# Differential attention: the head's output normalized in place, feature by feature, instead of transposed to tokens and back

## The chip, the cores and the metric

The kernel runs on all 8 cores of one Trainium2 chip. Each core computes one batch element of its own; the cores exchange nothing. The metric is the device time of the slowest core in microseconds (us).

## What is computed

The reference is two layers of a mixer with a feed-forward block. For each layer, with x of 2048 tokens by 1024 features per batch element:

```
h    = rms_norm(x); proj = h @ w_in
mix  = concat(gmlp(..), ssd(..), pool(..), diff_attn(..))     # 4 x 256 features
x    = x + mix @ w_out
h    = rms_norm(x); x = x + (silu(h @ w_gate) * (h @ w_up)) @ w_down
```

The change touches the differential attention alone: 4 heads, values of 64 features, two maps of queries and keys of 32 features each.

```
q, k = rms_norm(q), rms_norm(k)                    # over 32 features
s    = q k^T * 32**-0.5 + alibi + causal           # maps c = 0, 1
p    = softmax(s)
o    = (p[0] - lam * p[1]) @ v                     # 64 features per head
o    = rms_norm(o, subln_w) * (1 - lam_init)       # over the 64 features
```

## The kernel before

Activations are kept feature-major in SBUF: `hT` and `mixT` hold 128 features on the partitions and 2048 tokens along the free axis, in eight chunks each. `mixT[:, 6:8, :]` receives the attention's 256 features. Every instruction is recorded by a small planner (`Prog`), which derives the waits from what each instruction reads and writes. Two engines that touch the same PSUM bank are ordered by it, also when both only read. Each engine runs its instructions in the order in which they were recorded. All operations of one kind have one line in the profile, that of the helper (197 a product, 201 a transpose, 212 an activation, 215 an elementwise operation of two tensors, 221 with a scalar, 230 a copy on ScalarE, 231 a copy elsewhere, 240 a reciprocal).

The attention stage begins with the projection of queries and keys into `qT2` and `kT2` (a product chain, then square, a product that sums, logarithm, exponential and two scalings for each of 16 slabs), then that of the values: for each of 16 token blocks eight products and one copy, by ScalarE and VectorE in turn, into `vaug`, where each head has its 64 value columns and a column of ones.

Then the loop (lines 843 to 944). Its units run over 8 slabs of 256 queries, 4 heads, and the key blocks of 128; head 0 skips key blocks that its slope makes negligible. A unit is one score product of 128 keys by 512 columns (two maps of 256 queries), with a second product that adds the mask on the diagonal, one exponential on ScalarE into `PT`, and one product with the values and the ones, which adds up in PSUM bank 2 or 3: 64 rows of outputs and, from the ones, row 64 with the sums of the softmax. Scores are issued two units ahead of the exponential. After a head's last unit the 65 rows are copied to one of two tiles `oTs`, by ScalarE for even heads and by VectorE for odd ones.

Three units later (`deferred`) the head's tile is transposed to token-major: four transposes of the outputs and four of the row of sums, in float32 (`emit_oT_transposes`). After the fourth head, `epilogue_a` runs twice, for each 128 queries: reciprocal of eight sums per token, the scalings by VectorE, the addition and the power -0.5 by GpSimd, and the norm over 64 features; six units later `epilogue_b` transposes the result back to features and ScalarE copies it into `mixT`. When all units are done, the deferred items are worked off, and the output projection follows on TensorE.

Of the kernel before, what the change touches and what calls it, by code (L numbers as in the profile page):

```python
# [244 lines left out]
NT = 16  # L245
# [4 lines left out]
EPS = 1e-6  # L250
# [5 lines left out]
CP_N1W, CP_N2W, CP_CONVW, CP_CONVB, CP_DCOL, CP_SSMNW, CP_PSCALE, CP_QNW, CP_KNW, CP_BS = 0, 8, 16, 40, 46, 48, 50, 52, 53, 54  # L256
NCOLP = 58
# [59 lines left out]
def build(nlayers=2, dbg=(), stop=None):  # L317
# [29 lines left out]
    P = Prog(nc, sem)  # L347
# [3 lines left out]
    mixT = sb("mixT", [128, 8, L], BF16)  # L351
# [139 lines left out]
    def layer(li, pre_normed=False):  # L491
# [293 lines left out]
        vflat = bm.alloc([128, NT, 324], BF16)  # L785
        vaug = vflat[:, :, 0:260].rearrange("p t (h e) -> p t h e", h=4)
# [5 lines left out]
        o0 = bm.alloc([128, 256], F32)  # L792
        o1 = bm.alloc([128, 256], F32)
        onbs = [bm.alloc([128, 256], BF16) for _ in range(2)]
        lt = bm.alloc([128, 32], F32)
# [4 lines left out]
        rc = small[:, 8:16]  # L800
        nr1 = small[:, 16:20]
        ss4 = small[:, 20:24]
        rs4 = small[:, 24:28]
# [8 lines left out]
        P.memset('pool', vflat[:, :, 260:324], 0.0)  # L812
        P.memset('pool', vaug[:, :, :, 64:65], 1.0)
# [26 lines left out]
        psSum = pst[:, 4:8, :].rearrange("p a b -> p (a b)").bitcast(F32)  # L840
# [37 lines left out]
        def emit_oT_transposes(qs, h):  # L878
            ot = oTs[(qs * 4 + h) % 2]
            for c in range(2):  # L880
                for j in range(2):
                    cols = slice(c * 256 + j * 128, c * 256 + (j + 1) * 128)
                    P.transpose(psA[:, 4 + j, (c * 4 + h) * 64:(c * 4 + h + 1) * 64], ot[0:64, cols], identf[0:64, 0:64])
                    P.transpose(psSum[:, j * 8 + c * 4 + h:j * 8 + c * 4 + h + 1], ot[64:65, cols], identf[64:65, 64:65])

        def epilogue_a(qb):
            j = qb % 2
            onb = onbs[j]
            P.recip(rc, psSum[:, j * 8:(j + 1) * 8])
            P.ts('dve', nr1, rc[:, 4:8], neglam, None, op0=ALU.mult)  # L890
            P.tt('dve', h4(o0), h4(psA[:, 4 + j, 0:256]), rc[:, 0:4].unsqueeze(2).to_broadcast([128, 4, 64]), ALU.mult)
            P.tt('dve', h4(o1), h4(psA[:, 4 + j, 256:512]), nr1.unsqueeze(2).to_broadcast([128, 4, 64]), ALU.mult)
            P.tt('pool', o0, o0, o1, ALU.add)
            P.tt('dve', o1, o0, o0, ALU.mult)
            P.rsum(ss4, h4(o1))
            P.ts('dve', ss4, ss4, 1.0 / 64, EPS, op0=ALU.mult, op1=ALU.add)
            P.tt('pool', rs4, ss4, neghalf[:, 0:1].to_broadcast([128, 4]), ALU.pow)
            P.tt('dve', h4(o1), h4(o0), rs4.unsqueeze(2).to_broadcast([128, 4, 64]), ALU.mult)
            P.stt(onb, o1, 1.0 - lam_init, rowp[:, RP_SUBLN:RP_SUBLN + 256], ALU.mult, ALU.mult)

        def epilogue_b(qb):
            ql = slice(qb * 128, (qb + 1) * 128)
            j = qb % 2
            ts0 = j * 2
            for jj in range(2):
                P.transpose(pst[:, ts0 + jj, :], onbs[j][:, jj * 128:(jj + 1) * 128], identb[:])
            P.copy('act', mixT[:, 6:8, ql], pst[:, ts0:ts0 + 2, :])
# [174 lines left out]
def host_pack(inputs):  # L1082
# [4 lines left out]
    for l in range(2):  # L1087
# [51 lines left out]
```

How the kernel before makes its waits and increments, by code:

```python
        def run(engname, e):  # L157
            for waits, thunk, tok in plan[engname]:
                if thunk is None:
                    for s, v in waits:
                        e.wait_ge(semh[s], v)
                    continue
                for s, v in waits[:-1]:
                    e.wait_ge(semh[s], v)
                ins = thunk(e)
                if waits:
                    s, v = waits[-1]
                    ins._wait_ge(semh[s], v)
                if tok is None:
                    pass
                elif tok[0].startswith('d_'):
                    ins.then_inc(semh[tok[0]], 16)
                else:
                    ins.then_inc(semh[tok[0]], 1)
```

## Time and profile before

| | us |
|---|---|
| the profiled execution | 2693.1 |
| span of its cores | 2687.8 to 2690.7 |
| timed runs | 2693.99 and 2852.33, median 2773.16 |
| busy in the span: TensorE, VectorE, ScalarE, GpSimd | 2125.7, 989.4, 874.1, 285.9 |

Busy time is that of the slowest core over its whole span. It is an average over stages with different limits; the stage that the change touches is read by itself, from windows of the trace.

### The profile page before, as it was taken

To read this page: it belongs to the slowest core of one execution; us is meant where nothing else is said; L and a number is where in the kernel's file an instruction comes from. 1 tells how busy PE (TensorE), PEld (TensorE's weight loads), DVE (VectorE), ACT (ScalarE), POOL (GpSimd) and SP (SyncE) were. 2 spreads that over 40 slices of the span, in tenths; PEclk is the share of its full clock that TensorE was granted. 3 is DMA by queue.
4 is the path that set the end of the run, shared out by engine and by line. 5 is a ranking of instruction groups with operands and counts; after the bars stand their busy time and mean duration, and the time that the engine had idled before them with its cause. 6 is when DMAs were issued, how large, how long until landed. Compare 5 with 4: busy or idle time off the path is not lost.

```text
span 2690.4 us, 26084 instructions; the slowest of 8 cores (2687.8 to 2690.7 us)
## 1 busy us (share of the span) xinstructions
PE 2125.7 (79%) x9656; PEld 941.3 (35%) x9828; DVE 989.4 (37%) x1912; ACT 874.1 (32%) x1512; POOL 285.9 (11%) x428
## 2 busy tenths in 40 slices
PE   4556755877879999999965486478778799999997
PEld 3222243433323344444312234343323334444443
DVE  2542055322114443334465403642221344333445
ACT  3322344446761211111142234354567231111111
POOL 0340032011000000000015102301110000000000
PEclk7777976878889999999977698696888899999999
DMA  6011020200000632312200302011000062213203
GB/s 153 9 17 16 1 24 0 32 0 1 0 1 6 95 48 38 41 16 24 26 0 1 32 0 24 1 17 15 1 1 0 1 94 32 36 28 48 24 1 125
DMA packets 56655, 69.19 MB, mean 26 GB/s; under 512 B 5456, under 2 KB 46416, under 8 KB 56528
## 3 DMA queue, kind: packets, MB, share of 16 engines
q0 software_dynamic: 51200, 49.63, 14.9%
q1 hardware_dynamic: 5328, 17.88, 2.1%
q8 instruction: 77, 1.26, 0.2%
q14 instruction: 50, 0.41, 0.1%
HBM read 108.75 MB, written 8.39 MB: 44 GB/s over the span
## 4 chain that ended last, share of the span: by engine, by line
PE 69%; DVE 13%; ACT 8%; POOL 4%; issue 4%; DMA 2%; another core or an unknown queue 0%; ACTq 0%; DVEq 0%; POOLq 0%; SPq 0%
PE psA L197 62%; ACT s_arena L212 6%; DVE s_arena L215 5%; PE psA L201 3%; DVE s_arena L225 3%; POOL s_arena L215 3%; PE pst L201 2%; PE pst L197 2%; ACT s_arena L230 1%; DMA s_arena<-x 1%; POOL s_small L215 1%; DVE s_xT L215 1%; DVE s_hT L225 1%; DMA out<-s_arena 1%; DVE s_small L237 0%
## 5 line engine op out<-in xcount | busy, mean ns | idle before, releaser
L197 PE MATMUL psA<-s_hT,s_arena 128*128 128x512 bf16 x3644 | 838.4, 386 | 8.3 <-ACT s_arena L212 4.6
L197 PE MATMUL psA<-s_arena 128*128 128x512 bf16 (+3 forms) x1632 | 402.9, 364 | 277.7 <-POOL s_arena L215 130.2
L197 PEld LDWEIGHTS psA<-s_hT,s_arena 128*128 128x128 bf16 x3712 | 368.6, 99 | 452.5 <-issue 28.3
L212 ACT ACTIVATE s_arena<-psA 128x512 bf16<-128x512 f32 (+1 forms) x354 | 210.2, 594 | 951.4 <-PE psA L197 891.0
L197 PE MATMUL psA<-s_mixT,s_arena 128*128 128x512 bf16 x1875 | 447.1, 385 | 16.5 <-DVE s_xT L215 12.7
L215 DVE TENSOR_TENSOR s_xT<-s_xT,psA 128x512 f32<-128x512 f32 x448 | 304.0, 687 | 120.2 <-PE psA L197 114.1
L197 PEld LDWEIGHTS psA<-s_arena 128*128 128x128 bf16 (+1 forms) x1662 | 128.4, 111 | 540.4 <-ACT s_arena L212 188.6
L215 DVE TENSOR_TENSOR s_mixT<-s_arena,psA 128x512 bf16<-128x512 bf16 x176 | 121.1, 688 | 478.5 <-PE psA L197 472.9
L197 PEld LDWEIGHTS psA<-s_mixT,s_arena 128*128 128x128 bf16 x1920 | 165.8, 98 | 288.0 <-DVE s_xT L215 125.1
L212 ACT ACTIVATE s_arena<-psA,s_cF 128x512 bf16<-128x512 f32 x352 | 229.3, 692 | 53.9 <-PE psA L197 53.4
L215 POOL TENSOR_TENSOR s_arena<-s_arena 128x256 f32<-128x256 f32 (+2 forms) x160 | 119.3, 746 | 777.5 <-DVE s_arena L215 700.8
L231 DVE COPY s_arena<-psA 65x512 f32<-65x512 f32 (+2 forms) x50 | 33.5, 670 | 381.0 <-PE psA L197 364.4
L212 ACT ACTIVATE s_arena<-pst,s_cF 128x512 bf16<-128x512 f32 x174 | 120.4, 692 | 45.8 <-PE pst L197 45.8
L201 PE MATMUL psA<-s_cF,s_arena 64*128 64x64 f32 (+1 forms) x384 | 106.3, 337 | 34.8 <-DMA s_arena<-x 31.7
L197 PE MATMUL psA<-s_arena,s_onesb 128*128 128x512 bf16 x133 | 61.6, 486 | 89.3 <-ACT s_arena L212 84.8
L197 PE MATMUL psA<-s_arena,s_hT 128*128 128x256 bf16 (+2 forms) x760 | 125.8, 321 | 4.0 <-DVE s_arena L225 2.9
L212 ACT ACTIVATE s_arena<-s_arena 128x512 f32<-128x512 f32 (+2 forms) x150 | 92.2, 615 | 105.9 <-DVE s_arena L215 71.4
L212 ACT ACTIVATE s_arena<-s_xT 128x512 bf16<-128x512 f32 x128 | 73.3, 622 | 129.5 <-PE psA L197 117.3
L225 DVE SCALAR_TENSOR_TENSOR s_hT<-s_xT,s_colp,s_arena 128x512 bf16<-128x512 f32 x128 | 86.2, 745 | 74.0 <-ACT s_arena L212 74.0
L201 PE MATMUL pst<-s_identb,s_arena 128*128 128x128 bf16 x256 | 39.8, 273 | 90.3 <-DVE s_arena L225 68.9
L201 PEld LDWEIGHTS psA<-s_cF,s_arena 64*128 64x128 f32 (+1 forms) x384 | 62.7, 171 | 65.2 <-issue 39.9
L197 PEld LDWEIGHTS psA<-s_arena,s_hT 128*128 128x128 bf16 x768 | 65.0, 112 | 50.2 <-issue 36.2
(82 smaller groups left out, 1263.2 us busy)
## 6 DMA issues: line engine op xcount, KB each, us to landing
s_arena<-ffn_w_gate POOLq DMA_DIRECT2D x10, 1024.0 KB, 12.8
s_arena<-ffn_w_up POOLq DMA_DIRECT2D x10, 1024.0 KB, 16.8
s_arena<-ffn_w_down POOLq DMA_DIRECT2D x10, 1024.0 KB, 10.4
s_arena<-x SPq DMA_DIRECT2D x16, 512.0 KB, 4.5
s_arena<-w_in POOLq DMA_DIRECT2D x8, 1024.0 KB, 12.2
out<-s_arena SPq DMA_DIRECT2D x16, 512.0 KB, 2.8
s_arena<-w_out POOLq DMA_DIRECT2D x4, 1024.0 KB, 11.1
s_arena<-w_in POOLq DMA_DIRECT2D x4, 512.0 KB, 13.7
```

Source lines behind the costliest of these rows:

```text
L197: return self.op('pe', lambda e: e.matmul(out, lhsT, rhs, start=start, stop=stop, **kw), reads=[lhsT, rhs], writes=[out])
L201: return self.op('pe', lambda e: e.transpose(out, in_, ident), reads=[in_, ident], writes=[out])
L212: return self.op('act', lambda e: e.activation(out, in_, func, **kw), reads=rd, writes=[out])
L215: return self.op(eng, lambda e: e.tensor_tensor(out, in0, in1, op), reads=[in0, in1], writes=[out])
L225: return self.op('dve', lambda e: e.scalar_tensor_tensor(out, in0, scalar, in1, op0, op1), reads=[in0, scalar, in1], writes=[out])
L230: return self.op(eng, lambda e: e.copy(out, in_), reads=[in_], writes=[out])
L231: return self.op(eng, lambda e: e.tensor_copy(out, in_), reads=[in_], writes=[out])
```

## The change

The output of a head stays feature-major. The values are laid out anew: for each pair of heads 192 columns with the first head's 64 values, a block of 64 in which columns 0 and 32 are ones and the rest zero, and the second head's 64 values. A window of 128 columns then gives, for an even head, outputs on partitions 0 to 63 and the sums on partition 64; for an odd head, outputs on partitions 64 to 127 and the sums on partition 32. Therefore the copy of the values is split in four per block, the tile is set to zero first, and the copy to `oTs` takes 128 rows.

Where the transposes were, `normalize_head` takes the reciprocal of the row of sums (one partition, 512 columns), multiplies its second half by minus lambda, spreads the row over 64 partitions by a float32 product with a row of ones into PSUM bank 4, multiplies and adds. After an odd head, when 128 features are there, it squares, sums over the 64 features of each head by a product with a block-diagonal matrix of ones into bank 5, takes logarithm and exponential for the power -0.5, and writes `mixT` directly.

```diff
-        P.memset('pool', vflat[:, :, 260:324], 0.0)
-        P.memset('pool', vaug[:, :, :, 64:65], 1.0)
+        P.memset('pool', vflat, 0.0)
+        for kc_ in range(2):
+            P.memset('pool', vf3[:, :, 192 * kc_ + 64:192 * kc_ + 65], 1.0)
+            P.memset('pool', vf3[:, :, 192 * kc_ + 96:192 * kc_ + 97], 1.0)
+        P.memset('pool', bd64b, 0.0)
+        P.memset('pool', bd64b[0:64, 0:64], 1.0)
+        P.memset('pool', bd64b[64:128, 64:128], 1.0)
+        P.ts('dve', sublncol, colp[:, CP_SUBLN:CP_SUBLN + 1], 1.0 - lam_init, None, op0=ALU.mult)
...
-            P.copy('act' if t % 2 else 'dve', vaug[:, t, :, 0:64], psA[:, b, 0:256].rearrange("p (h d) -> p h d", h=4))
+            for kc_ in range(2):
+                for hh_ in range(2):
+                    c0 = 192 * kc_ + 128 * hh_
+                    hsrc = (2 * kc_ + hh_) * 64
+                    P.copy('act' if (t + hh_) % 2 else 'dve', vf3[:, t, c0:c0 + 64], psA[:, b, hsrc:hsrc + 64])
...
-            P.mm(psA[:, ob, :], vflat[:, kb, h * 65:h * 65 + 128], PT[b], start=first, stop=last)
+            w0 = 192 * kc + 64 * hh
+            P.mm(psA[:, ob, :], vf3[:, kb, w0:w0 + 128], PT[b], start=first, stop=last)
             if last:
                 ot = oTs[(qs * 4 + h) % 2]
-                P.copy('dve' if h % 2 else 'act', ot[0:65, :], psA[0:65, ob, :])
+                P.copy('dve' if h % 2 else 'act', ot, psA[:, ob, :])
...
+        def normalize_head(qs, h):
+            kc, hh = h // 2, h % 2
             ot = oTs[(qs * 4 + h) % 2]
+            R = slice(64 * hh, 64 * hh + 64)
+            ps_ = 64 if hh == 0 else 32
+            row = ot[ps_:ps_ + 1, :]
+            P.recip(row, row)
+            P.ts('dve', ot[ps_:ps_ + 1, 256:512], ot[ps_:ps_ + 1, 256:512], neglam[ps_:ps_ + 1, :], None, op0=ALU.mult)
+            P.mm(psA[R, 4, :], Uf[ps_:ps_ + 1, ps_:ps_ + 64], row, start=True, stop=True)
+            P.tt('dve', ot[R, :], ot[R, :], psA[R, 4, :], ALU.mult)
+            P.tt('dve', oh[R, :], ot[R, 0:256], ot[R, 256:512], ALU.add)
+            if hh == 1:
+                sl = slice(qs * 256, (qs + 1) * 256)
+                P.act(sqp, oh, AF.Square)
+                P.mm(psA[:, 5, 0:256], bd64b, sqp, start=True, stop=True)
+                P.act(rsp, psA[:, 5, 0:256], AF.Ln, scale=1.0 / 64, bias=EPS)
+                P.act(rsp, rsp, AF.Exp, scale=-0.5)
+                P.stt(mixT[:, 6 + kc, sl], oh, sublncol, rsp, ALU.mult, ALU.mult)
...
         def fire(item):
             _, kind, args = item
-            if kind == 'T':
-                qs_, h_ = args
-                emit_oT_transposes(qs_, h_)
-                if h_ == 3:
-                    epilogue_a(2 * qs_)
-                    epilogue_a(2 * qs_ + 1)
-                    deferred.append([6, 'E', 2 * qs_])
-                    deferred.append([6, 'E', 2 * qs_ + 1])
-            else:
-                epilogue_b(args)
+            normalize_head(*args)
```

## Rows read from the trace of the kernel before

**Rows 1.** Windows of layer 0: length; busy us (count) by engine; clock, DMA, GB/s.
```profile
449.20:497.50 48.30, 37.12 (x144) 13.52 (x145) 22.84 (x39) 28.82 (x49) 1.81 (x3) 0.92 0.00 1
497.50:511.60 14.10, 14.10 (x129) 12.47 (x129) 4.92 (x11) 3.85 (x9) 0.46 (x1) 1.00 0.49 76
512.30:796.60 284.30, 229.22 (x863) 90.32 (x861) 50.98 (x141) 174.68 (x293) 25.09 (x29) 0.81 0.03 4
796.60:810.20 13.60, 2.64 (x13) 1.61 (x14) 6.51 (x19) 0.37 (x1) 3.48 (x4) 0.57 0.00 0
```

**Rows 2.** Timeline of ScalarE in the loop: start, us, operation; first and eighth exponential.
```profile
724.29 0.68 ACT L212 ACTIVATE s_arena<-pst,s_cF 128x512 bf16<-128x512 f32 x1
...
728.31 1.28 ACT L212 ACTIVATE s_arena<-psA,s_cF 128x512 bf16<-128x512 f32 x2
```

**Rows 3.** Timeline around an even head's end; in brackets idle time and its releaser.
```profile
736.51 0.58 ACT L230 COPY s_arena<-psA 65x512 f32<-65x512 f32 x1 [0.48 <-PE psA L197]
...
737.96 0.38 PE L197 MATMUL pst<-s_arena 128*128 128x512 bf16 x1
...
741.35 0.69 ACT L212 ACTIVATE s_arena<-psA,s_cF 128x512 bf16<-128x512 f32 x1 [1.38 <-PE psA L197]
...
742.21 0.69 ACT L212 ACTIVATE s_arena<-pst,s_cF 128x512 bf16<-128x512 f32 x1 [0.17 <-PE pst L197]
```

**Rows 4.** Groups of VectorE by form: count, busy us, mean ns, idle before.
```profile
L231 DVE COPY s_arena<-psA 65x512 f32<-65x512 f32 x32 | 22.0, 686 | 362.8 <-PE psA L197 362.8
...
L215 DVE TENSOR_TENSOR s_arena<-s_arena 128x256 f32<-128x256 f32 x32 | 13.6, 425 | 29.0 <-POOL s_arena L215 29.0
...
L240 DVE RECIPROCAL s_small<-pst 128x8 f32<-128x8 f32 x32 | 6.5, 203 | 46.4 <-PE pst L201 46.4
...
L231 DVE COPY s_arena<-psA 128x64 f32<-128x64 f32 x2 | 0.5, 225 | 1.6 <-PE psA L197 1.6
...
L221 DVE TENSOR_SCALAR s_small<-s_small 128x1 f32<-128x1 f32 x2 | 0.3, 153 | 0.1
```

**Rows 5.** Timeline of the SSM scan and norm: float products, square, sum, logarithm, exponential.
```profile
361.00 2.02 PE L197 MATMUL psA<-s_cF,s_arena 128*128 128x128 f32 x8
...
371.91 0.63 ACT L212 ACTIVATE s_arena<-s_arena 128x512 bf16<-128x512 f32 x1 [1.42 <-DVE s_arena L215]
...
372.60 0.61 PE L197 MATMUL psA<-s_arena,s_onesb 128*128 128x512 bf16 x1 [3.46 <-ACT s_arena L212]
...
373.30 0.60 ACT L212 ACTIVATE s_arena<-psA 128x512 f32<-128x512 f32 x1 [0.76 <-PE psA L197]
...
373.93 0.63 ACT L212 ACTIVATE s_arena<-s_arena 128x512 f32<-128x512 f32 x1
```

**Rows 6.** Timeline: the two epilogues of one slab, and the first of the next.
```profile
708.78 0.68 ACT L212 ACTIVATE s_arena<-pst,s_cF 128x512 bf16<-128x512 f32 x1
...
711.00 0.37 ACT L230 COPY s_mixT<-pst 128x256 bf16<-128x256 bf16 x1 [1.54 <-PE pst L201]
...
716.22 0.37 ACT L230 COPY s_mixT<-pst 128x256 bf16<-128x256 bf16 x1 [4.85 <-PE pst L201]
...
756.81 0.37 ACT L230 COPY s_mixT<-pst 128x256 bf16<-128x256 bf16 x1 [1.54 <-PE pst L201]
```

**Rows 7.** Group by form: the float products of the SSM scan.
```profile
L197 PE MATMUL psA<-s_cF,s_arena 128*128 128x128 f32 x256 | 55.1, 384 | 0.0
```

**Rows 8.** Groups by form of ScalarE and GpSimd.
```profile
L212 ACT ACT_TABLE_LOAD x13 | 16.7, 1283 | 13.6 <-PE psA L197 9.6 <-DVE s_arena L225 3.7
...
L234 POOL MEMSET s_arena<- 128x1024 bf16 x2 | 1.9, 951 | 16.4 <-DVE s_mixT L225 16.4
...
L212 ACT ACTIVATE s_arena<-psA 128x64 f32<-128x64 f32 x2 | 0.4, 224 | 4.8 <-PE psA L197 4.8
```

**Rows 9.** Timeline: the last exponential and the first output projection of layer 0.
```profile
795.89 0.68 ACT L212 ACTIVATE s_arena<-psA,s_cF 128x512 bf16<-128x512 f32 x1
...
810.30 30.36 PE L197 MATMUL psA<-s_mixT,s_arena 128*128 128x512 bf16 x128
```

More of the change, by code:

```diff
@@ L254 @@
 NEGV = -30000.0
-CP_N1W, CP_N2W, CP_CONVW, CP_CONVB, CP_DCOL, CP_SSMNW, CP_PSCALE, CP_QNW, CP_KNW, CP_BS = 0, 8, 16, 40, 46, 48, 50, 52, 53, 54
-NCOLP = 58
+CP_N1W, CP_N2W, CP_CONVW, CP_CONVB, CP_DCOL, CP_SSMNW, CP_PSCALE, CP_QNW, CP_KNW, CP_BS, CP_SUBLN = 0, 8, 16, 40, 46, 48, 50, 52, 53, 54, 58
+NCOLP = 59
 RP_GMNW, RP_DTB, RP_ALOG, RP_LQ1, RP_LK1, RP_LQ2, RP_LK2, RP_SUBLN = 0, 256, 260, 264, 296, 328, 360, 392
@@ L784, in layer @@
         kT2 = bm.alloc([128, 2, 2, L], BF16)
-        vflat = bm.alloc([128, NT, 324], BF16)
-        vaug = vflat[:, :, 0:260].rearrange("p t (h e) -> p t h e", h=4)
+        vflat = bm.alloc([128, NT * 384], BF16)
+        vf3 = vflat.rearrange("p (t c) -> p t c", c=384)
         PT = [bm.alloc([128, 512], BF16) for _ in range(3)]
@@ L791, in layer @@
         rsq = oTs[1]
[L792 to L795, printed above, removed]
+        oh = bm.alloc([128, 256], F32)
+        sqp = bm.alloc([128, 256], BF16)
+        rsp = bm.alloc([128, 256], F32)
+        bd64b = bm.alloc([128, 128], BF16)
+        lt = rsp[:, 0:32]
         s1 = small[:, 0:1]
@@ L799, in layer @@
         qnws = small[:, 4:6]
[L800 to L803, printed above, removed]
+        sublncol = small[:, 8:9]
         P.tt('dve', lt, rowp[:, RP_LQ1:RP_LQ1 + 32], rowp[:, RP_LK1:RP_LK1 + 32], ALU.mult)
@@ L834, in layer @@
                 P.mm(psA[:, b, 0:256], hT[:, dc, t * 128:(t + 1) * 128], pD2[:, dc, :], start=(dc == 0), stop=(dc == 7))
-            P.copy('act' if t % 2 else 'dve', vaug[:, t, :, 0:64], psA[:, b, 0:256].rearrange("p (h d) -> p h d", h=4))
+            for kc_ in range(2):
[3 more added lines that the diff above has]
+                    P.copy('act' if (t + hh_) % 2 else 'dve', vf3[:, t, c0:c0 + 64], psA[:, b, hsrc:hsrc + 64])
         pO = [load_piece(0, w_out_d[li][:, 0:512].rearrange("(c p) n -> p c n", p=128), 512),
               load_piece(1, w_out_d[li][:, 512:1024].rearrange("(c p) n -> p c n", p=128), 512)]
-        psSum = pst[:, 4:8, :].rearrange("p a b -> p (a b)").bitcast(F32)
         S3 = pst[:, 8:16, :].rearrange("p a b -> p (a b)").bitcast(F32)
@@ L878, in emit_oT_transposes @@
-        def emit_oT_transposes(qs, h):
+                P.copy('dve' if h % 2 else 'act', ot, psA[:, ob, :])
+        def normalize_head(qs, h):
+            kc, hh = h // 2, h % 2
             ot = oTs[(qs * 4 + h) % 2]
[L880 to L907, printed above, removed]
+            R = slice(64 * hh, 64 * hh + 64)
[3 more added lines that the diff above has]
+            P.ts('dve', ot[ps_:ps_ + 1, 256:512], ot[ps_:ps_ + 1, 256:512], neglam[ps_:ps_ + 1, :], None, op0=ALU.mult)
@@ L1098, in host_pack @@
         colp[l, :, CP_BS:CP_BS + 4] = f('gm_bs')[l].T
+        colp[l, :, CP_SUBLN] = f('da_subln_w')[l][p % 64]
         rowp[l, 0, RP_GMNW:RP_GMNW + 256] = f('gm_norm_w')[l].reshape(256)
```

## The prediction

> **What bounds the kernel now.** The sum is made against the profiled execution: 2693.1 us, of which its slowest core's span is 2690.7. Two timed runs are shown, 2693.99 and 2852.33 us; their median, 2773.16, is the middle of two times and the time of no run, so I hold to the execution that has a trace. I read the stretches first [rows 1]. Per layer the change touches three: the projection of the values (14.1 us), the attention loop (284.3 us) and its drain, in which the last head is finished before the output projection starts (13.6 us). The second layer's stretches are alike, so I work out one and double it.
>
> In the loop ScalarE is busy 174.7 us and TensorE 229.2 of 284.3: neither is full. An undisturbed run of exponentials starts one every 0.574 us ((728.31 - 724.29) / 7) [rows 2]; TensorE keeps up at its higher clock. A layer has 263 units (the loop's 293 ScalarE instructions [rows 1] less 16 head copies and 14 copies into mixT), so 263 x 0.574 = 151.0 us is the floor and 133.3 us are gaps. Three kinds stand in the trace:
> - After the last unit of an even head ScalarE waits 0.48 us for the last product and copies it, 0.58 us [rows 3]. 16 x 1.06 = 17 us; the change keeps this. Odd heads are copied by VectorE, 0.69 us [rows 4].
> - When a head's eight transposes run, ScalarE starves: 1.38 us at 741.35, and then 0.17 before each of three exponentials, because TensorE has fallen to its lower clock (a 512-column product takes 0.38 us at the higher one [rows 3] and 0.61 after idle [rows 5]).
> - Once per query slab the two epilogues, a ping-pong of VectorE and GpSimd, hold TensorE at its next transposes: from the end of the exponential at 708.78 to the end of the copy at 716.22 ScalarE does no exponential for 7.1 us [rows 6].
>
> One slab as a check: from 711.00 to 756.81 [rows 6] lie 45.8 us for 49 units; 49 x 0.574 = 28.1, so 17.7 us of gaps, 2.1 of them copies. Without the copies the loop loses 133.3 - 17 = 116.3 us.
>
> **What the change removes.** All 512 float transposes of both layers, the 64 bf16 ones, both epilogues with GpSimd's additions and powers, and ScalarE's copies into mixT. So the transposing and epilogue gaps go entirely. What is late next is the new normalization, since it runs in line: it is called three units after a head ends, and at that point it puts a TensorE product into the queue that waits for VectorE, and, on odd heads, a ScalarE square that waits for both. Behind the product stand the next scores (two units are prepared, no more); behind the square stand all further exponentials.
>
> **The two new durations.** Call the reciprocal of one 512-wide row R and the one-row float product M.
> - R: the trace has only reciprocals of 8 elements, 203 ns [rows 4]. VectorE's copies from PSUM are 225 ns for 64 elements and 686 for 512, which is 159 ns + 1.03 ns each. Eight elements should then take 167; the reciprocal is 36 ns over that, 5.5 ns an element in all: 0.16 + 512 x 5.5 ns = 3.0 us. Lower end: the 36 ns are a fixed cost and it runs like a copy, 0.69 us. Upper end: the one-element operation at 153 ns is its base, then (203 - 153) / 7 = 7.1 ns and 3.8 us; all 203 ns proportional is excluded by that same one-element row. I take 3.0, from the rows with the same source. That one partition is used instead of 128 saves nothing, since 65 x 512 and 128 x 512 rows cost alike.
> - The Trainium skill, "VectorE: DVE Perf Modes", section "Walkthrough: the 8-slice pipeline in each mode", says that the reciprocal is an iterated divide with a repeat count of 8, on an engine of 0.96 GHz; my estimate from it is 8.3 ns an element, 4.4 us, which would make the total below about 2887 instead of 2797. The row leans that way but not so far: it should then show 225 ns for 8 elements, not 203.
> - M: the trace has no such product. Lower end: one pass of a bf16 512-column product, 0.38. Upper: a float product of 128 columns is two records (256 for 128 products [rows 7]), and four of them take 2.02 us with their weight loads [rows 5], 0.5 each; four times that for 512 columns is 2.0. I take two cold records of 0.61 and a weight load, M = 1.3, as TensorE has been waiting before it.
>
> The other steps: VectorE's row times lambda on one partition, 256 wide, 0.35 (between 153 ns for one and 425 for 256 elements [rows 4]); the product with the broadcast, 0.69; the sum, 0.43; square, logarithm and exponential of 256 columns, 0.42, 0.39, 0.42. The last three come from the same chain in the SSM norm, 0.63, 0.60, 0.63 for 512 columns [rows 5], less 256 x 0.84 ns (ScalarE takes 224 ns for 64 columns [rows 8]). Handoffs are 0.03 (logarithm to exponential) to 0.1 there. The three functions already alternate in the norms without table loads: there are 14 loads in the whole run, 13 of them on this line [rows 8], and none among the loop's 293 ScalarE instructions, counted above.
>
> **Even heads.** Let c be the end of the copy. The float product can start at c + 0.03 + R + 0.02 + 0.35 + 0.06 = c + R + 0.46 = c + 3.46. TensorE is ready for it at c + 2.0 (three exponentials and a product after the copy), so it waits 1.5 us. Two exponentials are prepared; the one after would start at c + 2.77 and now does at c + R + 0.46 + M + 0.45. Loss R + M - 1.86 = 2.44 us, against some 1.4 before.
>
> **Odd heads.** From the copy's end c: R, 0.35, M, 0.69, 0.43, square 0.42, product 0.34, 0.39, 0.42, with 0.3 us of handoffs, then the next exponential at c + R + M + 3.33; undisturbed it would be at c + 0.43. Loss R + M + 2.90 = 7.2 us, and it comes twice a slab where the epilogue came once.
>
> **Clock.** The loop's granted clock is 0.81 now [rows 1], a mix of 1.2 and 2.4 GHz; the gaps in which TensorE idles stay. A cold unit starts 0.85 us after the one before, 0.28 over 0.574. I count four after each odd chain and some two after an even one: 3 us a slab (2 to 5); of the old gaps some 2 were of this kind.
>
> **Sum of the loop, one layer.** 16 x 2.44 + 15 x 7.2 + 8 x 3 = 39 + 108 + 24 = 171 us (the last odd head is in the drain), against 116.3: +54.7. Drain: now from the last exponential's start at 795.89 to the output projection at 810.30, 14.4 us [rows 9]; after, the copy ends at 0.69 + 0.48 + 0.69 = 1.86, then R + M + 2.47 until TensorE is free, 8.6: -5.8.
>
> **The values' copies.** One copy per block becomes four of 64 columns, alternating between ScalarE and VectorE. The kernel's bookkeeping orders two engines that read one PSUM bank, so the four go one after another: 4 x (0.225 [rows 4, 8] + 0.05) = 1.1 us a block, against 14.1 / 16 = 0.88 us of TensorE. It becomes the bound: 16 x 0.22 = +3.5 us (0 if handoffs were nothing, +7 if they are 0.1 us). GpSimd's memset of 6144 columns is 6 x 0.95 = 5.7 us [rows 8], with the small ones 7, behind the query and key projections (48.3 us before the values [rows 1]); without that cover it would be 7 us a layer. Setup on VectorE is one small operation.
>
> **Total.** 54.7 - 5.8 + 3.5 = 52.4 a layer, 104 us for two: 2693.1 + 104 = 2797; I put 2800.
>
> **Rivals.**
> - The reciprocal is as fast as a copy (R = 0.69): on the other side. TensorE then never waits on even heads, loss M - 0.32 = 1.0; odd heads lose 4.9; 16 + 73 + 20 = 109 against 116.3. With the drain at -8.1 and the values at +3.5 a layer wins 12 us: 2669, and 2607 with M at 0.38 as well. The point from which it decides: each 0.1 us of R is 64 x 0.1 = 6.4 us (half that below 1.54); no change at R = 1.25, 2% at R = 2.2. Against it are the 36 ns that 8 elements take over a copy; for it, that this excess may be fixed.
> - The reciprocal is dearer: at 3.8 us, 2797 + 51 = 2848, and with M at 2.0 as well 2893. By the skill's count, as above, 2887.
> - M is wrong: 2.0 gives +45 (2842), 0.38 gives -59 (2738). The Trainium skill, "FP8 and Floating Point Precision", section "TensorE Precision Notes", counts four passes through the array for a true float product; at 0.61 + 3 x 0.425 my estimate from it is 1.9 us and 2835, near the upper end, and no row here separates passes from weight loads.
> - Logarithm and exponential reload ScalarE's tables: 32 pairs x 2 x 1.28 = 82 us more, 2879. Against it: the query and key norms alternate square, logarithm and exponential with no load.
> - The change not doing what it says: the transposes do go, whatever else; what may fail is only that their place on the path is empty.
>
> **How the numbers follow.** Two per cent, 54 us, is about what a measurement of this kernel can tell from no change. Chances: the chain with R between 2.2 and 3.5, 0.62; dearer reciprocal or product (2840 to 2890), 0.15; cheap reciprocal (2607 to 2700), 0.12; a middle R of 1.3 to 2.2 or a cheap product (2700 to 2747), 0.09; tables, 0.02. Leaving out the cheap end and a rest above 2890, the range is 2705 to 2890. Slower 0.76; same 0.18, from the middle and the upper part of the cheap case; faster 0.06, the cheap case with a cheap product.
>
> **What would show it.** In the changed trace: reciprocals 1 x 512 near 3 us; TensorE waiting on VectorE before the float product about 1.5 us on even heads and 2.6 on odd ones; ScalarE idle some 5 us before each of 32 squares; drain near 8.6 us; values stretch 17 to 18 us; loops near 339 us; no new table loads. The prediction is wrong if reciprocals are under 2.2 us, or if exponentials run on beneath the odd chain.

## The result, and the profile after

The changed kernel takes 1.0671 of the time of the kernel before (95% interval 1.0657 to 1.0684); their medians are 2919.3 and 2694.9 us. The ratio, unlike the medians, leaves out runs in which half of the chip ran slower. The profiled execution took 2875.15 us, where the prediction's sum said 2797: 182 us more than before and not 104. First the stretches of layer 0, columns as in [rows 1]: queries and keys, values, loop, drain.

```profile
449.20:500.00 50.80, 37.83 (x145) 13.67 (x146) 27.03 (x41) 30.04 (x50) 6.83 (x9) 0.90 0.00 0
500.00:517.20 17.20, 15.56 (x135) 12.94 (x134) 7.84 (x34) 7.11 (x34) 1.27 (x2) 1.00 0.50 63
517.20:894.70 377.50, 259.49 (x660) 68.61 (x660) 166.22 (x155) 190.72 (x325) 0.00 (x0) 0.71 0.02 3
894.70:903.40 8.70, 2.38 (x4) 0.41 (x5) 5.49 (x5) 0.45 (x2) 0.00 (x0) 0.80 0.00 0
```

The loop went from 284.3 to 377.5 us [rows 1], values (first product to first exponential) from 14.7 to 17.2, the drain (end of the last exponential to the output projection) from 13.6 to 8.7. VectorE's work in the loop trebled (50.98 to 166.22 us), TensorE does fewer operations (863 to 660), ScalarE a few more (293 to 325), and none of the three is full. From the start of the first to that of the last exponential the two loops take 376.8 and 374.1 us, before 283.5 and 282.2: 185 us, all of the loss and a little more. So the waits are to be read. An odd head's end, as a timeline (start, us, operation; in brackets the idle time ahead and its releaser):

```profile
804.51 0.69 DVE L231 COPY s_arena<-psA 128x512 f32<-128x512 f32 x1 [6.28 <-PE psA L197]
...
805.24 3.34 DVE L240 RECIPROCAL s_arena<-s_arena 1x512 f32<-1x512 f32 x1
808.61 0.34 DVE L221 TENSOR_SCALAR s_arena<-s_arena,s_small 1x256 f32<-1x256 f32 x1
809.01 1.07 PE L197 MATMUL psA<-s_arena,s_cF 1*64 1x512 f32 x2 [2.80 <-DVE s_arena L221]
810.12 0.69 DVE L215 TENSOR_TENSOR s_arena<-s_arena,psA 64x512 f32<-64x512 f32 x1 [1.16 <-PE psA L197]
810.84 0.42 DVE L215 TENSOR_TENSOR s_arena<-s_arena 64x256 f32<-64x256 f32 x1
811.30 0.42 ACT L212 ACTIVATE s_arena<-s_arena 128x256 bf16<-128x256 f32 x1 [5.53 <-DVE s_arena L215]
...
812.94 0.67 ACT L212 ACTIVATE s_arena<-psA,s_cF 128x512 bf16<-128x512 f32 x1
```

The copy ends at 805.20; undisturbed the next exponential would start 0.43 us later, here it starts at 812.94, 7.31 us late. Each instruction starts within 0.1 us of the end of the one above it (the rows left out at the end are the square's product, logarithm and exponential): one chain over three engines, and ScalarE stands in it for 5.53 us although all exponentials after the square have nothing to do with it. An even head:

```profile
821.72 3.34 DVE L240 RECIPROCAL s_arena<-s_arena 1x512 f32<-1x512 f32 x1 [8.17 <-ACT s_arena L230]
...
825.50 1.96 PE L197 MATMUL psA<-s_arena,s_cF 1*64 1x512 f32 x2 [1.62 <-DVE s_arena L221]
827.39 1.03 PE L197 MATMUL psA<-s_arena 128*128 128x512 bf16 x2
...
828.10 0.69 ACT L212 ACTIVATE s_arena<-psA,s_cF 128x512 bf16<-128x512 f32 x1 [3.51 <-PE psA L197]
...
828.95 0.69 ACT L212 ACTIVATE s_arena<-pst,s_cF 128x512 bf16<-128x512 f32 x1 [0.17 <-PE pst L197]
829.81 0.69 ACT L212 ACTIVATE s_arena<-psA,s_cF 128x512 bf16<-128x512 f32 x1 [0.17 <-PE psA L197]
```

The float product waits 1.62 us for the row, runs 1.96 us where the odd head's ran 1.07, and the next scores stand behind it; two exponentials were prepared, and ScalarE waits 3.51 us for the third. The last two rows, 0.86 us apart and not 0.574, are units at the lower clock. The granted clock in windows around the two float products is 1.00 (2.4 GHz) in the odd head's and 0.50 (1.2 GHz) in the even head's; from 828.0 to 830.5 it is 0.50 as well:

```profile
809.00:810.10 1.10, 1.07 (x2) 0.19 (x2) 0.00 (x0) 0.00 (x0) 0.00 (x0) 1.00 0.00 0
825.50:827.50 2.00, 2.00 (x3) 0.39 (x4) 0.00 (x1) 0.00 (x0) 0.00 (x0) 0.50 0.00 0
```

The groups of these operations, over both layers (count, busy us, mean ns, idle ahead):

```profile
L240 DVE RECIPROCAL s_arena<-s_arena 1x512 f32<-1x512 f32 x64 | 214.0, 3343 | 131.9 <-ACT s_arena L230 130.7
...
L197 PE MATMUL psA<-s_arena,s_cF 1*64 1x512 f32 x128 | 100.4, 876 | 140.4 <-DVE s_arena L221 140.4
...
L212 ACT ACT_TABLE_LOAD x13 | 16.7, 1283 | 12.1 <-PE psA L197 8.0 <-DVE s_arena L225 3.9
...
L212 ACT ACTIVATE s_arena<-s_arena 128x256 bf16<-128x256 f32 x32 | 13.3, 416 | 208.3 <-DVE s_arena L215 208.3
```

TensorE waits 140.4 us for the rows, and ScalarE 208.3 us ahead of the 32 squares (6.5 each), all of it on VectorE.

### The profile page after: what moved, and what is told of

It is laid out like the page before. It is cut to its first block, busy times and chain, and to the rows that moved or that the text cites. A ratio compares the mean times of both kernels' runs of the same rounds, so it can differ in the third digit from the quotient of the medians.

```text
span 2873.6 us, 25488 instructions; the slowest of 8 cores (2868.9 to 2873.6 us)
## 1 busy us (share of the span) xinstructions
PE 2205.9 (77%) x9412; PEld 897.6 (31%) x9412; DVE 1232.2 (43%) x1962; ACT 912.6 (32%) x1624; POOL 239.0 (8%) x376
## 3 DMA queue, kind: packets, MB, share of 16 engines
q0 software_dynamic: 51200, 49.63, 13.6%
## 4 chain that ended last, share of the span: by engine, by line
PE 65%; DVE 19%; ACT 9%; issue 3%; POOL 2%; DMA 2%; ACTq 0%; DVEq 0%; SPq 0%; POOLq 0%
PE psA L197 62%; DVE s_arena L240 7%; ACT s_arena L212 7%; DVE s_arena L215 5%; DVE s_arena L225 3%; POOL s_arena L215 2%; ACT s_arena L230 2%; PE pst L197 1%; DMA s_arena<-x 1%; DVE s_arena L231 1%; PE psA L201 1%; DVE s_arena L221 1%; DVE s_xT L215 1%; DVE s_hT L225 0%; DMA out<-s_arena 0%
## 5 line engine op out<-in xcount | busy, mean ns | idle before, releaser
L197 PE MATMUL psA<-s_arena 128*128 128x512 bf16 (+4 forms) x1694 | 460.6, 398 | 347.0 <-POOL s_arena L215 130.0
L212 ACT ACTIVATE s_arena<-psA 128x512 bf16<-128x512 f32 (+2 forms) x386 | 222.4, 576 | 970.4 <-PE psA L197 911.8
L197 PEld LDWEIGHTS psA<-s_arena 128*128 128x128 bf16 (+1 forms) x1694 | 142.2, 117 | 711.0 <-ACT s_arena L212 314.6
L240 DVE RECIPROCAL s_arena<-s_arena 1x512 f32<-1x512 f32 x64 | 214.0, 3343 | 131.9 <-ACT s_arena L230 130.7
L212 ACT ACTIVATE s_arena<-s_arena 128x512 f32<-128x512 f32 (+4 forms) x214 | 118.8, 555 | 315.1 <-DVE s_arena L215 278.8
L197 PE MATMUL psA<-s_arena,s_cF 1*64 1x512 f32 (+1 forms) x136 | 103.2, 851 | 149.2 <-DVE s_arena L221 140.4
L215 DVE TENSOR_TENSOR s_arena<-s_arena,psA 64x512 f32<-64x512 f32 (+2 forms) x128 | 87.8, 686 | 153.3 <-PE psA L197 106.3
L197 PE MATMUL psA<-s_arena,s_hT 128*128 128x512 bf16 (+2 forms) x768 | 128.2, 323 | 2.9 <-DVE s_arena L225 2.9
L215 POOL TENSOR_TENSOR s_arena<-s_arena 128x256 f32<-128x256 f32 (+2 forms) x128 | 95.6, 747 | 284.1 <-DVE s_arena L215 207.8
L231 DVE COPY s_arena<-psA 128x512 f32<-128x512 f32 (+1 forms) x50 | 33.6, 672 | 146.2 <-PE psA L197 129.6
```

Source lines behind the costliest of these rows:

```text
L197: return self.op('pe', lambda e: e.matmul(out, lhsT, rhs, start=start, stop=stop, **kw), reads=[lhsT, rhs], writes=[out])
L212: return self.op('act', lambda e: e.activation(out, in_, func, **kw), reads=rd, writes=[out])
L215: return self.op(eng, lambda e: e.tensor_tensor(out, in0, in1, op), reads=[in0, in1], writes=[out])
L231: return self.op(eng, lambda e: e.tensor_copy(out, in_), reads=[in_], writes=[out])
L240: return self.op('dve', lambda e: e.reciprocal(out, in_), reads=[in_], writes=[out])
```

## The experiments

My theory: the loss is the chain in line, with the one-row reciprocal at its head, because it is queued three units after its head, in front of scores on TensorE and of exponentials on ScalarE. The rivals: the float product and the clock carry it; the added work costs the same wherever it stands. Sizes are read from the loops, since the kernel before itself differs by about a per cent from chip to chip: from the first exponential to the end of the last, for each layer the median of the eight cores, both layers added. That is 567.1 us before and 752.3 us after the change, 185 us more. The row of windows shown for a kernel is layer 0 on the core of its profile, columns as above. Ratios are to the kernel before, measured beside it.

**Without the reciprocal.**

```diff
-            P.recip(row, row)
+            P.ts('dve', row, row, 0.0, 1e-8, op0=ALU.mult, op1=ALU.add)
```

> Leaves out the reciprocal: an operation of the same place and shape (1x512, in place) writes a constant into the row, so the output is not normalized by the sums. Chain theory: the row operation falls from 3.34 us to some 0.65 us (twice the 0.34 of the 1x256 product). The odd heads save all of that, 2.7 us, the even heads only down to the 1.54 us at which the product stops waiting, 1.8 us: 32 x 4.5 = 144 us, so 2731 us where the kernel after takes 2875 and the one before 2694 (ratio 1.014). Rival, the float32 product and the clock carry the loss: the row operation is hidden behind the three units, under 30 us are saved, 2845 us or more (1.056).

```profile
512.07:806.30 294.23, 237.36 (x660) 62.98 (x660) 75.55 (x155) 187.86 (x325) 0.00 (x0) 0.76 0.02 4
```

Ratio 0.9937 (0.99 to 0.9974): with no reciprocal the change would cost nothing. The loops are 181 us shorter, against 144 expected; the core shown is the slowest, and on two others the loops, 285 and 283 us, are within 1.3 us of those before the change. The stand-in took 0.42 us, so by the expectation's reckoning the odd heads save 2.9 and the even ones 1.8, 151 in all. Some 20 of the rest lie in the float product: its records fall from 876 to 730 ns, and the mean from its start to VectorE's multiplication from 1.61 to 1.29 us, as more products run at the higher clock. The last 10 us I put down to the units' clock.

```profile
L197 PE MATMUL psA<-s_arena,s_cF 1*64 1x512 f32 x128 | 82.6, 730 | 6.2 <-DVE s_arena L221 6.2
```

TensorE's wait for the row is nearly gone (140.4 to 6.2 us). The rival, that the three units hide the reciprocal, is out.

**Three reciprocals.**

```diff
             P.recip(row, row)
+            P.recip(row, row)
+            P.recip(row, row)
```

> The reciprocal of the row is taken three times in place (the same value comes out). Chain theory: nothing hides the two added ones, 64 x 2 x 3.34 = 428 us, 3300 us (ratio to the kernel before 1.226). Rival, part of the reciprocal runs beside other work, as the even heads' share might: 32 x 6.7 = 214 us, 3090 us (1.147).

The profiled span is 3340.1 us, 466 over the 2873.6 of the changed kernel; by the median of the eight cores, 3325.8 and 2871.3, it is 455. Nothing hides the added ones (428 us). The rest is the float product: from its start to VectorE's multiplication every one of the 64 heads now takes 2.00 us, the value at the lower clock, where the mean was 1.61 (64 x 0.39 = 25 us).

**A bf16 row for the product.**

```diff
-            P.ts('dve', ot[ps_:ps_ + 1, 256:512], ..., neglam[ps_:ps_ + 1, :], None, op0=ALU.mult)
-            P.mm(psA[R, 4, :], Uf[ps_:ps_ + 1, ps_:ps_ + 64], row, start=True, stop=True)
+            rowb = rsp.bitcast(BF16)[ps_:ps_ + 1, :]
+            P.ts('dve', rowb[:, 0:256], row[:, 0:256], 1.0, None, op0=ALU.mult)
+            P.ts('dve', rowb[:, 256:512], row[:, 256:512], neglam[ps_:ps_ + 1, :], None, op0=ALU.mult)
+            P.mm(psA[R, 4, :], bd64b[ps_:ps_ + 1, ...], rowb, start=True, stop=True)
```

> The broadcasting product takes a bf16 copy of the row, so it makes one pass and not four; VectorE pays one more 1x256 operation of 0.34 us in the chain. Chain theory: M falls from a mean of 1.6 us to some 0.45, less 0.34 for the added operation: 64 x 0.8 = 51 us, 2824 us (ratio 1.048). Rival, the product's length is hidden or unimportant: 22 us slower from the added operation, 2897 us (1.075). Rival, the float32 product is the main cost: more than 100 us, under 2775 (1.03).

```profile
514.81:858.10 343.29, 217.45 (x629) 62.11 (x629) 172.50 (x186) 189.63 (x325) 0.00 (x0) 0.74 0.02 3
...
L197 PE MATMUL psA<-s_arena 1*64 1x512 bf16 x64 | 32.5, 508 | 153.0 <-DVE s_arena L221 153.0
```

Ratio 1.0431 (1.0382 to 1.048); the loops are 61 us shorter (32 and 28), against 51 expected. From the product's start to VectorE's multiplication passes a mean of 0.55 us where it was 1.61. So the product is a real term, about 2.4% of the time, and the smaller one: the loss of 6.7% stays for the larger part.

**TensorE kept busy.** Bf16 products into an unused PSUM bank where it waits.

```diff
+            fill(6)
             P.mm(psA[R, 4, :], Uf[ps_:ps_ + 1, ps_:ps_ + 64], row, start=True, stop=True)
 ...
+                fill(6)
                 P.mm(psA[:, 5, 0:256], bd64b, sqp, start=True, stop=True)
+                fill(4)
```

> Adds bf16 products of 512 columns into an unused PSUM bank in the places where TensorE waits: six before each broadcasting product, six before and four after each sum product of an odd head. Clock theory: TensorE stays at its higher clock, the float32 product takes 1.07 and not a mean of 1.6 us (-34 us), and units after a normalization run at 0.57 rather than 0.85 us (some -40 us): 2800 us (ratio 1.039). Rival, the loss is the chain alone and the clock is a bystander: nothing gained, and the added products stand in the way for up to 1 us a head, 2875 to 2930 us (1.067 to 1.088).

```profile
515.25:853.50 338.25, 283.45 (x978) 85.82 (x996) 166.20 (x155) 183.45 (x325) 0.00 (x0) 0.92 0.02 3
```

Ratio 1.0418 (1.0363 to 1.0473); the loops are 76 us shorter with more work on TensorE. The granted clock of the loop rises from 0.71 to 0.92; the time from product to multiplication falls from 1.61 to 1.18 us, 28 us for 64 heads; the other 48 I put down to units that run at the higher clock. The clock is a part of the loss, and it follows from the waits: it came back in the kernel without the reciprocal too (0.76), with nothing added.

**Nine units instead of three.** The same instructions, queued later.

```diff
             if last:
+                for d in [d for d in deferred if (d[2][0] * 4 + d[2][1]) % 2 == (qs * 4 + h) % 2]:
+                    deferred.remove(d)
+                    fire(d)
 ...
-                deferred.append([3, 'T', (pu[0], pu[1])])
+                deferred.append([9, 'T', (pu[0], pu[1])])
```

> Same instructions, only later: normalization is queued nine units after the head's end rather than three (or just ahead of the copy that reuses its buffer). Placement theory: six units more hide 3.44 us. Even heads keep only the product itself (1.6 of 3.6 to 3.7 us), odd heads keep 7.9 - 3.4 = 4.5: 32 x (2.0 + 3.4) = 173 us if every head had nine units to wait; the first two slabs have not, and the odd heads' own chain on ScalarE stays, so some 130 us, 2745 us (ratio 1.019). Rival, the added work costs the same wherever it stands: 2875 us (1.067).

```profile
515.78:830.90 315.12, 232.69 (x660) 63.15 (x660) 166.21 (x155) 188.38 (x325) 0.00 (x0) 0.77 0.02 4
```

Ratio 1.0145 (1.0113 to 1.0177): the loops are 124 us shorter, 130 expected. The counts and VectorE's busy time are those of the changed kernel (660 operations of TensorE, 166.21 us): only the place is another. That the work costs the same wherever it stands is out.

**In four stages.** Reciprocal at once; product, multiplication and sum eight units later; square and its product three after that; logarithm, exponential and last multiplication two after that.

```diff
-                deferred.append([3, 'T', (pu[0], pu[1])])
+                stage_a(pu[0], pu[1])
+                deferred.append([8, 'B', (pu[0], pu[1])])
 ...
+            if h % 2:
+                deferred.append([3, 'C', (qs, h)])
 ...
+            deferred.append([2, 'D', (qs, h)])
```

> Same instructions again, in four stages: reciprocal and product with lambda right behind the copy, the float32 product and the two VectorE operations eight units later, square and sum product three units after that, logarithm, exponential and the last multiplication two units after that. Placement theory: no ScalarE instruction waits for VectorE or TensorE any more; what is left for a slab is four float32 products (0.73 each) and two times 1.2 us of ScalarE, some 5.4 us where the kernel with nine units loses 16 to 28; the first two slabs keep most of theirs. Some 80 us less per layer than with nine units: 2575 us (ratio 0.955). Rival, after the deferral the rest is the work itself and not its waits: 2735 us (1.015).

```profile
513.28:775.90 262.62, 217.99 (x660) 58.50 (x660) 165.70 (x155) 184.36 (x325) 0.00 (x0) 0.84 0.03 4
```

Ratio 0.9756 (0.9724 to 0.9788): the same instructions that made the kernel 6.7% slower make it 2.4% faster, and the loops are 232 us shorter than in the changed kernel. But the theory said 0.955. ScalarE's groups in the last four slabs (618.4 to 775.9) show what I had left out:

```profile
L212 ACT ACTIVATE s_arena<-psA,s_cF 128x512 bf16<-128x512 f32 x124 | 81.2, 694 | 14.1 <-PE psA L197 13.9
L212 ACT ACTIVATE s_arena<-pst,s_cF 128x512 bf16<-128x512 f32 x61 | 42.4, 695 | 7.2 <-PE pst L197 7.2
L212 ACT ACTIVATE s_arena<-s_arena 128x256 bf16<-128x256 f32 (+1 forms) x16 | 6.7, 416 | 7.7 <-DVE s_arena L215 7.2
L230 ACT COPY s_arena<-psA 128x512 f32<-128x512 f32 x8 | 4.7, 585 | 5.1 <-PE psA L197 4.0 <-DVE s_arena L240 1.1
```

21.3 us of waits for scores, which stand behind float products; 7.7 ahead of squares, since on VectorE the multiplication of one head stands behind the 3.34 us of the next; and 5.1 ahead of the even heads' copies. One instance of the first two:

```profile
656.07 3.34 DVE L240 RECIPROCAL s_arena<-s_arena 1x512 f32<-1x512 f32 x1 [0.20 <-ACT s_arena L230]
...
657.07 1.07 PE L197 MATMUL psA<-s_arena,s_cF 1*64 1x512 f32 x2
...
658.56 0.69 ACT L212 ACTIVATE s_arena<-psA,s_cF 128x512 bf16<-128x512 f32 x1 [0.78 <-PE psA L197]
...
661.00 0.42 ACT L212 ACTIVATE s_arena<-s_arena 128x256 bf16<-128x256 f32 x1 [1.75 <-DVE s_arena L215]
```

**Wide ones.** This takes the chain's one-row steps away: 64 columns of ones between the two heads of a pair make the product with the values write each sum to the 64 partitions beside the output.

```diff
-                P.copy('dve' if h % 2 else 'act', ot, psA[:, ob, :])
+                normalize_head(qs, h, ob)
 ...
-            P.recip(row, row)
-            P.ts('dve', ot[ps_:ps_ + 1, 256:512], ...)
-            P.mm(psA[R, 4, :], Uf[ps_:ps_ + 1, ps_:ps_ + 64], row, start=True, stop=True)
-            P.tt('dve', ot[R, :], ot[R, :], psA[R, 4, :], ALU.mult)
-            P.tt('dve', oh[R, :], ot[R, 0:256], ot[R, 256:512], ALU.add)
+            P.recip(rs[R, :], psA[Z, ob, :])
+            P.tt('dve', o[R, :], psA[R, ob, 0:256], rs[R, 0:256], ALU.mult)
+            P.stt(t1_[R, :], psA[R, ob, 256:512], neglam[R, :], rs[R, 256:512], ALU.mult, ALU.mult)
+            P.tt('dve', o[R, :], o[R, :], t1_[R, :], ALU.add)
 ...
+            if pu[4] and pu[1] % 2:
+                deferred.append([9, 'C', (pu[0], pu[1])])
```

> V is stored with 64 columns of ones between the two heads of a pair, so the product with V itself writes the sums to the 64 partitions beside the head's output; the copy out of PSUM, the one-row reciprocal, the product with lambda and the float32 product go, a reciprocal of 64x512 that reads the sums and writes to the output's partitions comes, and VectorE alone does the heads (3.34 + three of 0.42 = 4.6 us a head); one copy per V block as before; square and on in two later stages. Theory: off TensorE and ScalarE the reciprocal costs nothing where a head has 8 units or more (4.6 us), and VectorE sets the first four slabs at 18.4 us: loop 4 x 18.4 + (43 + 37 + 49 + 55 units) x 0.574 = 179, with ScalarE's 16 x 1.2 some 190 us against 283.5 before: 2693 - 2 x 94 = 2505 us (ratio 0.93). Rivals: a reciprocal on 64 partitions costs more than on one, or the PSUM bank that it holds stalls the next products: 2600 us or more (0.965); the reciprocal costs the same wherever it is: 2860 us.

Ratio 0.9221 (0.9178 to 0.9264). In this kernel a pair's buffer is written again in the first slabs before its last multiplication has read it, so there the attention's output is not the reference's; so it is in the variant with logarithms below, built on this one. The kernel next shown queues that multiplication first.

> As the first kernel with wide ones, but a pair's later stages are always queued ahead of the heads that reuse its buffers (the first slabs only); everything that is timed stays. Theory: the same 2505 us (ratio 0.93). Rival, the order of the first slabs mattered for the time: their stages now wait for VectorE earlier, 10 us more per layer, 2525 us (0.937).

```profile
528.93:719.30 190.37, 162.64 (x602) 43.96 (x600) 148.65 (x139) 170.54 (x308) 0.65 (x1) 0.95 0.05 6
...
L240 DVE RECIPROCAL s_arena<-psA 64x512 f32<-64x512 f32 x64 | 214.7, 3355 | 68.2 <-PE psA L197 67.2
```

With that order: 0.9236 (0.9182 to 0.9291), with all of the output computed. The loop is 190.4 us (190 expected; 284.2 before), although the 64 reciprocals cost what they did, 214.7 us: they read PSUM that TensorE has left, and from the fifth slab on nobody on TensorE or ScalarE waits for them. ScalarE in the last four slabs (604 to 719.3), against the rows of the staged kernel:

```profile
604.00:719.30 115.30, 108.56 (x407) 26.96 (x406) 76.96 (x72) 115.05 (x209) 0.00 (x0) 1.00 0.00 1
...
L212 ACT ACTIVATE s_arena<-psA,s_cF 128x512 bf16<-128x512 f32 x124 | 79.9, 708 | 0.0
L212 ACT ACTIVATE s_arena<-pst,s_cF 128x512 bf16<-128x512 f32 x61 | 43.3, 710 | 0.0
L212 ACT ACTIVATE s_arena<-s_arena 128x256 bf16<-128x256 f32 (+1 forms) x16 | 6.7, 416 | 0.3
```

No exponential waits; ScalarE is busy 115.05 of these 115.30 us and bounds them. The loss that is left lies in the first slabs, at VectorE's pace: in the second it is busy 22.90 of 23.40 us, in the third 20.90 of 21.30.

**Two attempts at the first slabs.** The reciprocal there as logarithm and exponential on ScalarE:

```diff
+            if qs < 3:
+                P.act(rs[R, :], psA[Z, ob, :], AF.Ln)
+                P.act(rs[R, :], rs[R, :], AF.Exp, scale=-1.0)
+            else:
                 P.recip(rs[R, :], psA[Z, ob, :])
```

> As the kernel with wide ones, but in the first three slabs, where VectorE is the bound, ScalarE takes the reciprocal as logarithm and exponential (two of about 0.5 us). Theory: these slabs fall from 18.4 to some 8.4, 13 and 17.6 us: 16 us per layer, 2473 us (ratio 0.918). Rival, these slabs are bound by the chain from one head to the next and not by VectorE's time: no difference, 2505 us.

```profile
L212 ACT ACTIVATE s_arena<-s_arena 64x512 f32<-64x512 f32 x12 | 7.5, 628 | 0.4
L212 ACT ACTIVATE s_arena<-psA 64x512 f32<-64x512 f32 x12 | 7.1, 592 | 8.3 <-PE psA L197 8.3
```

Ratio 0.9276 (0.9234 to 0.9317), no gain; the loop is 196.2 us where the kernel that it was built on has 190.8. By the starts of their exponentials the first three slabs take 59.5 us, with VectorE alone 53.5. The rows are ScalarE's from these slabs (527.6 to 587.1). 24 added operations of some 0.6 us are 14 us of its own time, and its logarithms wait 8.3 us for the heads' last products in the queue where the exponentials stand too; its idle time fell by 8 us only, from 18.7 to 10.4. Then more room for the lag, four PSUM banks for the products and normalization in place:

```diff
-            ob = 2 + (qs * 4 + h) % 2
+            ob = Obanks[(qs * 4 + h) % 4]
 ...
-            P.tt('dve', o[R, :], o[R, :], t1_[R, :], ALU.add)
+            P.tt('dve', mixT[R, 6 + h // 2, qs * 256:(qs + 1) * 256], o[R, :], t1_[R, :], ALU.add)
 ...
-                deferred.append([9, 'C', (pu[0], pu[1])])
+                deferred.append([24, 'C', (pu[0], pu[1])])
```

> As that, but the heads' products go round four PSUM banks rather than two, the head's output goes straight into its place in bf16 and is normalized there, and the later stages are queued 24 units after the pair: VectorE may fall three heads behind in the first slabs and catch up in the later ones. Theory: the first four slabs, which lose 4.0, 15.0, 7.0 and 4.0 us to VectorE's 18.4 us a slab, keep little beyond ScalarE's own 2.4 each; some 18 us less per layer, 2470 us (ratio 0.917). Rival, VectorE's lag comes back as a wait of the square or of a bank in the later slabs: no difference, 2505 us.

Ratio 0.9257 (0.9152 to 0.9363), no gain, the loop 192.5 us: the rival. The first slab falls from 8.6 to 4.8 us and the second from 23.4 to 17.8, and the third pays it back (21.3 to 33.6):

```profile
558.90 0.47 DVE L225 SCALAR_TENSOR_TENSOR s_mixT<-s_mixT,s_small,s_arena 128x256 bf16<-128x256 bf16 x1
...
559.41 0.38 ACT L212 ACTIVATE s_arena<-psA 128x256 f32<-128x256 f32 x1 [13.34 <-DVE s_mixT L225]
```

The logarithm of one pair waits 13.34 us for the buffer that the last multiplication of the pair ahead still has to read, and that stands on VectorE behind the heads it is late with. With a second such buffer:

```diff
+            rp = [rsp, oTs[1][:, 256:512]][(h // 2) % 2]
-            P.act(rsp, psA[:, 5, 0:256], AF.Ln, scale=1.0 / 64, bias=EPS)
+            P.act(rp, psA[:, 5, 0:256], AF.Ln, scale=1.0 / 64, bias=EPS)
```

> As the kernel with four banks, with two buffers rather than one for the factor of the root mean square, so that the logarithm of one pair no longer waits for the last multiplication of the pair ahead, which stands on VectorE behind the heads it is late with. Theory: that wait, 13.3 us in the third slab, goes and VectorE's lag is made up in the later slabs: 2 x 13 us, 2465 us (ratio 0.915). Rival, the lag turns into a wait at the next buffer down the line (a bank, the other factor): no difference to two banks, 2490 us (0.924).

Ratio 0.9255 (0.9212 to 0.9299), the loop 187.0 us: 5.5 us a layer less than with one such buffer, 3.5 less than with two banks, and not 13. In the loop (512.5 to 699.4) half of the wait is still there, at the same place: the pair two ahead now holds the buffer, and its last multiplication stands on VectorE behind late heads as before.

```profile
L212 ACT ACTIVATE s_arena<-psA 128x256 f32<-128x256 f32 x15 | 6.2, 414 | 7.3 <-DVE s_mixT L225 7.3
```

The intervals of the versions overlap: 3.5 us a layer are 0.3% of the time, too little to be told by the ratios. The one with two banks is the simplest and, within what the ratios can tell, as fast.

**One copy per block of values.**

```diff
-                    P.copy('act' if (t + hh_) % 2 else 'dve', vf3[:, t, c0:c0 + 64], psA[:, b, hsrc:hsrc + 64])
+            P.copy('act' if t % 2 else 'dve', vf3[:, t, :].rearrange(...)[:, :, 0:3:2, :],
+                   psA[:, b, 0:256].rearrange(...))
```

> Undoes one part: V goes out of PSUM in one strided copy per block, as before the change, and not in four of 128x64. Theory: from the first copy to the first exponential the layer takes what it took before, 2.4 us less than in the kernel after: 2870 us, too little to be told from the time alone and to be read in the stage. Rival, the strided copy is itself dearer than the old one: no difference in the stage.

```profile
497.08 14.19 PE L197 MATMUL psA<-s_arena,s_hT 128*128 128x256 bf16 x128
...
511.79 1.27 ACT L212 ACTIVATE s_arena<-psA,s_cF 128x512 bf16<-128x512 f32 x2
```

In layer 0 the first exponential follows 14.7 us after the first product, as before the change; in the changed kernel that is 17.2 us. The four copies cost 2.4 us there, and the strided one nothing. The products take 14.19 us in all three kernels, and the four copies of a block keep up with them:

```profile
510.75 0.21 ACT L230 CAST s_arena<-psA 128x64 bf16<-128x64 f32 x1 [0.42 <-DVE s_arena L231]
...
512.50 0.21 ACT L230 CAST s_arena<-psA 128x64 bf16<-128x64 f32 x1 [0.42 <-DVE s_arena L231]
```

That is the same place of the round two blocks on: 1.75 us, 0.88 a block, TensorE's own pace. The loss is the lag with which they begin (the first starts at 502.95, when VectorE is done with the keys) and which they can't make up. In layer 1 there is no such loss: the same stretch takes 17.1 us before the change, 15.2 to 17.3 on the cores of the changed kernel and 14.6 to 17.2 here. The time of the single run (2895.91 us) can't show any of it, as expected.

## Why the prediction came out as it did

The direction, the mechanism and the places of the waits held; three sizes were too small, and all in the loop. The sum of the loop was put at +54.7 us a layer, and the trace has +93.3 and +91.8. So the time, 2875, lies in the stated range, but in the part of it that was given to a dearer reciprocal or product (2840 to 2890, chance 0.15), while R itself lies where the main case had it (2.2 to 3.5). The range held; the sum for the main case, 2797, was 78 us short.

- **Formulas of the heads.** Odd: R + M + 2.90 = 3.34 + 1.11 + 2.90 = 7.35, the row says 7.31. Even: the wait before the product was put at 1.5 us and is 1.62; the odd one at 2.6 and is 2.80. Which instruction stands behind which was read rightly from the code and the trace of before.
- **R**, taken as 3.0 from 8 elements, is 3.343 us for 512. 62 x 0.34 = 21 us of the missing 76 (62 heads end in the two loops, two in the drains). Both shapes, 203 ns for 8 and 3343 for 512, give 6.23 ns an element; the copy's slope was the wrong base. The Trainium skill, "VectorE: DVE Perf Modes" ("Walkthrough: the 8-slice pipeline in each mode"), gives the reciprocal a repeat count of 8. My estimate from it, 8.3 ns an element and 4.4 us, was too high: the row says 6.5 ns an element, all included. The rival of a cheap reciprocal was rightly the one on which the sign hung: without it the ratio is 0.9937.
- **M**, taken as 1.3 from two records of 0.61 at the lower clock and a weight load, has two values, 1.1 and 2.0 us from its start to VectorE's multiplication, as the clock stands; in layer 0, 19 of 32 are above 1.4, and the mean of both layers is 1.61. 62 x 0.31 = 19 us. The Trainium skill, "FP8 and Floating Point Precision" ("TensorE Precision Notes"), has four passes for a true float product: the trace's durations agree. Two bf16 products of 512 columns end 0.59 us after the start of the first at the higher clock, one alone 0.38, so they follow at 0.21; at the lower clock the row at 827.39 gives 1.03 less the 0.61 of one alone, 0.42. Four of these, and the tail that one product has beyond its step (0.17 and 0.19), are 1.01 and 1.87, near the rows' 1.07 and 1.96, and my estimate from the page, 1.9, was nearer to the slow value than the one taken. The trace has two records for such a product, so the passes themselves are not seen.

```profile
892.92 0.38 PE L197 MATMUL psA<-s_M,s_identb 128*128 128x512 bf16 x1
893.13 0.59 PE L197 MATMUL psA<-s_arena 128*128 128x512 bf16 x2
```

- **Clock.** Three us a slab were counted; what remains of the 76 after R and M, 36 us, makes it about 5 (24 + 18 us a layer for 8 slabs). That is a remainder, no measurement of its own; filling TensorE's waits gave back 48 us outside the product, of the 84 that this would make. The loop's granted clock fell from 0.81 to 0.71.
- **Drain** -5.8 forecast, -5.0 measured (9.4 us from the last exponential to the output projection; the product was a slow one there), as reasoned. **Values** +3.5 a layer forecast; +2.4 in layer 0 and about -0.6 in layer 1 (17.1 us before, 16.5 by the median of the cores after). The copies were not the bound: a block's four take 0.88 us and not 1.1, so the loss is their lag at the start. And the layers are not alike here, as the prediction had assumed; before the change TensorE's products alone take 16.60 us in layer 1, with a granted clock of 0.85 over the stretch.

```profile
1796.85 16.60 PE L197 MATMUL psA<-s_arena,s_hT 128*128 128x256 bf16 x128 [2.94 <-DVE s_arena L225]
```

- **No table loads**: 13 on that line, as before. **Squares**: ScalarE waits 6.5 us ahead of each and not some 5, by R and M.
- **A slip in the rivals**: 2669 less the 59 us of a cheap product is 2610, not 2607.

The sizes and the experiments fit: in the two loops R is worth 181 us by its removal, M 61, and filling the waits 76. They overlap, and their sum is more than the 185 lost, as a shorter wait lifts the clock as well and 116 us a layer of old gaps went at the same time. What was not tried is a reciprocal on fewer elements per partition in this layout (the kernel before did 8, in 203 ns, because it had transposed).

## What to carry to other kernels

Count a chain between engines by where its instructions stand in the queues, not by its work: the same instructions gave 1.067, 1.0145 and 0.9756 at three places, and an instruction of an engine that sets the pace must not be queued before its operands are there. Before an operation goes to one partition, ask how long its free dimension is; VectorE's reciprocal costs 3.34 us for 512 elements whether 1 or 64 partitions hold them, so where a product that runs anyway can write the sums to all those partitions, the step that broadcasts the row is superfluous. When a lag is given more room, look for the next buffer it will block.

## What the hardware showed that was not expected

The reciprocal of 1x512 took 3343 ns and of 64x512, out of PSUM and onto other partitions, 3355: the partitions cost nothing. The one-row float product has two durations, 1.07 us at a granted clock of 1.00 and 1.96 at 0.50, and few lie between; with 10 us of reciprocals ahead of it, all 64 took the longer one. Some 320 more products in TensorE's loop, on top of 660 operations, made the loop 39 us shorter, with the granted clock at 0.92 in place of 0.71. Reciprocals of 214 us in all cost the loops 181 us in one place and nothing that can be seen in the last slabs in another.
